# Sample rows of the values as one stacked operand, and gate logits from unsplit float32 x in four column groups

## The chip, the cores and the metric

The kernel runs on the 8 cores of one Trainium2 chip, one program on all of them with other data. The cores 0 to 3 are one die, the cores 4 to 7 the other. Each core has TensorE (matrix products, into PSUM), VectorE, ScalarE, GpSimd and SyncE, and its DMA queues bring weights from HBM to SBUF. The metric is the device time of the slowest core, in microseconds (us), the median of several executions. A profile shows one execution of its slowest core.

## The reference, cut to what matters

One layer of a streaming encoder for 512 prompt rows and 64 sample rows of width 1024. What the change touches is the first projection:

```python
h = rmsnorm(x, g_mix)                    # x: prompt (512 rows) and sample (64 rows)
z = h @ w_in                             # columns [pool u 512 | q 512 | k 512 | v 512 | gate 8]
v = z[..., 1536:2048]                    # attention values, also an output
logf = log_sigmoid(z[..., 2048:] + b_f)  # forget gate of 8 heads, an output
c_all = cumsum(concat([logf_hist, logf]))
o_fox = fox_attention(q, k_all, v_all, c_all[:, nh:], c_all, ...)  # logits + c[t] - c[s]
```

After it come the pooling mixer, the output projection, an attention into 256 memory rows, a feed-forward block with a short convolution, and a last norm. All arrays are float32.

## The kernel before

Every core computes keys, values and gate for all 576 rows (its own order of rows, padded), and the rest for its own 76 rows. Arrays lie with the features on the partitions, in `KT` = 8 blocks of 128; `T` = 576, `TP` = 512, `TS` = 64.

**Split products.** Where a product has to be exact to float32 in one pass per part, both sides are split in a high part rounded to `F32R` and a low part, the remainder: `x_hi`, `x_lo`, `w_hi`, `w_lo`. A product is then three: high by high, low x by high w, high x by low w. ScalarE makes the high parts (`copy`), VectorE the low ones (`minus`, `scaled_minus`). Plain float32 operands are used elsewhere; the profile shows two records for each such product.

**The weight stream.** `ORDER` lists all weights as units of 128 x 1024, which SyncE's queue loads in turn to slots (`w_raw`); a unit's slot comes free when TensorE has counted `weight_used` for the unit before in it. The units of the feed-forward block are used as plain float32 (`DIRECT`).

**TensorE's order** is written out by hand. First `WARM` = 30 products on a cleared tile. Then the value stage: four units `v` of two feature blocks each. For every block, five token tiles (four of 128 prompt rows, one of 64 sample rows) are the stationary side and 512 weight columns move past, into PSUM banks 0 to 4; the low parts by `w_lo` of both blocks follow at the unit's end (lines 717, 720 and 734). Within the last unit stand the statistics (lines 725 to 728): the squares' sums `ssq` against a matrix of 1/1024, once to get the mean squares along a row and then, by seven products of a single column, down a column for the four prompt tiles, the sample tile and two ranges of the core's own rows. Then `keys(0)`, the gate, the statistics of the memory, `keys(1)`, `queries` and `keys` by turns, the memory keys, and the attention. The gate (lines 762 to 773): weights `wf_split` with the high part in columns 0 to 7 and the low part in 32 to 39, so that one product with `x_hi` gives both and a second with `x_lo` the third; 16 products of 512 columns in bank 2 and 16 of 64 in bank 3.

Two later stages have small stationary sides: the sample attention (line 922) and the feed-forward block (`packed`, lines 1091 and 1097) send four products to the four groups of 32 array columns, whose outputs are PSUM partitions 0, 32, 64 and 96 on.

**The other engines.** ScalarE rounds x and the first weights by turns, then squares `x_raw` in place, copies the gate weights, rounds the memory rows, takes the roots after the statistics, and copies the values out of PSUM with each row's scale `col`. VectorE makes the low parts by turns with the weights', sums the squares, and after `keys(0)` turns the gate's PSUM rows to `z`:

```python
for out, r in ((z_min, slice(0, HEADS)), (z, slice(32, 40))):
    nc.vector.tensor_tensor(out[:, 0:TP], ps[r, 2, :], row[r, 0:TP], ALU.mult)
    ins = nc.vector.tensor_tensor(out[:, TP:T], ps[r, 3, 0:TS], row[r, TP:T], ALU.mult)
```

GpSimd clears tiles, waits for the last block of x, issues four small loads (`cache_logf`, `valid`, `late`, `x_own`), clears `ones` for the scans of the gate, and then makes the low parts of the keys (line 604) and copies of them.

Of the kernel before, what the change touches and what calls it, by code (L numbers as in the profile page):

```python
# [22 lines left out]
F32R = mybir.dt.float32r  # L23
# [161 lines left out]
def build(nc):  # L185
# [27 lines left out]
    with ctx:  # L213
# [94 lines left out]
        end_k = here[0]  # L308
        here[0] = region_k
# [66 lines left out]
        wf_split = place("wf_split", [P, KT, 40], F32R)  # L376
        here[0] = at["k_f32"]
        here[0] = at["v_sb"] + 10 * 1024
        q_tok = place("q_tok", [M, DPOOL])
        here[0] = at["k_f32"]  # L380
# [59 lines left out]
        warm = sem("warm")  # L440
# [140 lines left out]
        def _(pool):  # L581
# [8 lines left out]

            pool.wait_ge(x_landed[KT - 1], 16)
# [4 lines left out]
            pool.wait_ge(ssq_ready, 1)  # L596
# [14 lines left out]
            pool.wait_ge(v_ready, 5)  # L611
# [41 lines left out]
        def _(pe):  # L653
# [48 lines left out]
            for i in range(WARM):  # L702
                ins = mm(ps[0:40, 7, 0:KT * 40], wf_split[:, 0, :], wf_split[:].rearrange("p k h -> p (k h)"), start=True, stop=True)
            ins.then_inc(warm, 1)
            mean = const("mean")
            for u in range(4):

                n, spans = UNIT["v", u], [token_tile(t) for t in range(5)]
                for i in range(2):
# [11 lines left out]
                    if k == 6:  # L721
# [5 lines left out]
                        for i, first in enumerate([0, P, 2 * P, 3 * P, 4 * P, MAIN0, U0]):  # L727
                            ins = mm(ps[:, 6, 2 * TS + i:2 * TS + i + 1], ssq[:, first:first + P], mean[:, 0:1], start=True, stop=True)
                        ins.then_inc(stats_done, 1)
                pe.wait_ge(weight_lo_ready, n + 1)  # L730
                for i in range(2):
                    k = 2 * u + i
                    for t, span in enumerate(spans):
                        ins = mm(ps[0:span.stop - span.start, t, :], x_hi[:, k, span], w_lo[raw_slot(n)][:, HALVES[i]], start=False, stop=k == KT - 1)  # L734
# [27 lines left out]
            for b, cols in ((2, slice(0, TP)), (3, slice(TP, T))):  # L762
                for k in range(KT):

                    both = (ps[0:40, b, 0:cols.stop - cols.start], wf_split[:, k, :], x_hi[:, k, cols])
                    one = (ps[0:HEADS, b, 0:cols.stop - cols.start], wf_split[:, k, 0:HEADS], x_lo[:, k, cols])
                    if k < KT - 1:
                        mm(*both, start=k == 0, stop=False)
                        mm(*one, start=False, stop=False)
                    else:  # L770
                        mm(*one, start=False, stop=False)
                        ins = mm(*both, start=False, stop=True)
# [7 lines left out]
            pe.wait_ge(v_ready, 5)  # L780
# [446 lines left out]
        def _(act):  # L1227
# [32 lines left out]
            for k in range(KT):  # L1260
                act.wait_ge(x_lo_ready, k + 1)
                nc.scalar.activation(x_raw[:, k, :], x_raw[:, k, :], ACT.Square).then_inc(sq_ready, 1)
# [730 lines left out]
```

## Time and profile before

| | us |
|---|---|
| median of 3 executions (316.39 to 318.0) | 316.88 |
| the profiled execution | 315.74 |
| its span on the slowest core, core 1 | 314.2 |
| spans of the other cores of die 0 | 312.1 to 313.6 |
| spans of the cores of die 1 | 295.9 to 296.5 |
| TensorE busy, core 1 | 302.9 (96%) |
| VectorE / ScalarE / GpSimd busy | 157.2 / 138.2 / 45.0 |

The span runs from a core's first instruction to its last. PE is TensorE's products, PEld its loads of the stationary side, DVE VectorE, ACT ScalarE, POOL GpSimd, SP SyncE. A product's duration in the profile includes its way through the array, so neighbours overlap: what a product costs in a row of products is the distance of two starts. The granted clock is the share of TensorE's 2.4 GHz that the chip lets through. A line number can be that of a helper.

### The profile page before, as it was taken

What the parts mean: (1) busy time and instruction counts of PE and PEld (TensorE: products, weight loads), DVE (VectorE), ACT (ScalarE), POOL (GpSimd) and SP (SyncE); (2) the same over time, 40 slices, a digit from 0 to 9 for tenths busy, and PEclk for the clock granted to TensorE, in tenths of its full rate; (3) what the DMA queues carried; (4) which work ended last, traced back from release to release, by engine and by line L of the source; (5) the groups of instructions that cost most, each with busy time, mean ns of one, the idle gap of its engine ahead of it and who ended that gap; (6) DMA issues with size and microseconds to landing.
All of it is one profiled execution on the core that took longest, in us unless ns stands there. A gap on an engine that the chain in (4) does not pass through costs nothing.

```text
span 314.2 us, 6713 instructions; the slowest of 8 cores (295.9 to 314.2 us)
## 1 busy us (share of the span) xinstructions
PE 302.9 (96%) x2453; PEld 206.7 (66%) x2453; DVE 157.2 (50%) x275; ACT 138.2 (44%) x248; POOL 45.0 (14%) x79
## 2 busy tenths in 40 slices
PE   7899999999999999999999999799999999999992
PEld 5677787988988789888767677554443434446430
DVE  0778297798715545540597853793012404043303
ACT  2786365663534365551686856654013202012202
POOL 3021000541618111130000000023011010101100
PEclk9988778888888888888888999999999999999998
DMA  6999812043566999502999999899999999999901
GB/s 142 295 339 317 299 54 82 4 160 110 200 199 205 324 296 339 186 17 91 296 325 329 343 339 356 264 286 323 331 349 328 338 325 319 323 317 353 342 21 50
DMA packets 22783, 77.87 MB, mean 248 GB/s; under 512 B 3142, under 2 KB 3462, under 8 KB 22624
## 3 DMA queue, kind: packets, MB, share of 16 engines
q1 hardware_dynamic: 21456, 75.41, 73.4%
q0 software_dynamic: 1296, 2.03, 2.1%
q8 instruction: 20, 0.33, 0.4%
q14 instruction: 11, 0.09, 0.1%
HBM read 75.80 MB, written 1.33 MB: 245 GB/s over the span
## 4 chain that ended last, share of the span: by engine, by line
PE 93%; DMA 2%; ACT 2%; issue 1%; DVE 1%; SPq 0%; ACTq 0%; DVEq 0%
PE ps L663 23%; PE ps L1091 18%; PE ps L664 18%; PE ps L1097 9%; PE ps L720 4%; PE ps L717 3%; PE ps L734 3%; DMA w_raw<-stream 2%; PE ps L902 2%; PE ps L881 1%; PE ps L1129 1%; PE ps L922 1%; PE ps L873 1%; PE ps L850 1%; PE ps L892 1%
## 5 line engine op out<-in xcount | busy, mean ns | idle before, releaser
L1520 DVE TENSOR_TENSOR w_lo<-w_raw,w_hi 128x1024 fp32r<-128x1024 f32 x56 | 68.7, 1257 | 39.6 <-ACT w_hi L1232 39.3
L1232 ACT ACTIVATE w_hi<-w_raw 128x1024 fp32r<-128x1024 f32 (+1 forms) x57 | 56.3, 1035 | 2.6 <-DMA w_raw<-stream 2.4
L1091 PE MATMUL ps<-w_raw,xt 128*32 128x512 f32 (+1 forms) x384 | 46.8, 559 | 0.0
L1097 PEld LDWEIGHTS ps<-w_raw,xt 128*32 128x32 f32 x384 | 12.5, 110 | 25.3 <-issue 23.9
L1097 PE MATMUL ps<-w_raw,xt 128*32 128x256 f32 (+1 forms) x384 | 27.8, 361 | 0.0
L1091 PE MATMUL ps<-w_raw,hidden 128*32 128x512 f32 x176 | 22.9, 593 | 0.0
L1802 DVE TENSOR_TENSOR a_t<-a_t,cst 128x8 f32<-128x8 f32 (+1 forms) x12 | 1.4, 158 | 36.6 <-ACT a_t L1232 36.6
L664 PE MATMUL ps<-x_hi,w_hi 128*128 128x288 f32 x64 | 19.1, 320 | 0.0
L664 PE MATMUL ps<-x_lo,w_hi 128*128 128x288 f32 x64 | 19.0, 318 | 0.0
L664 PE MATMUL ps<-mem_hi,w_hi 128*128 128x256 f32 x64 | 18.1, 317 | 0.0
L1232 ACT ACTIVATE a_t<-ps 128x256 f32<-128x256 f32 (+3 forms) x12 | 2.8, 284 | 34.4 <-PE ps L1131 34.4
L664 PE MATMUL ps<-mem_lo,w_hi 128*128 128x256 f32 x64 | 17.4, 305 | 0.0
L1091 PEld LDWEIGHTS ps<-w_raw,xt 128*32 128x32 f32 x384 | 11.5, 110 | 7.2 <-issue 1.2
L650 POOL DMA_DIRECT2D conv_a<-ab_rest x12 | 6.2, 518 | 66.6 <-ACT ab_rest L1232 66.6
L664 PEld LDWEIGHTS ps<-mem_hi,w_hi 128*128 128x128 f32 x64 | 14.1, 220 | 2.0 <-issue 1.9
L1097 PEld LDWEIGHTS ps<-w_raw,hidden 128*32 128x32 f32 x176 | 5.7, 110 | 13.2 <-issue 13.2
L664 PEld LDWEIGHTS ps<-mem_lo,w_hi 128*128 128x128 f32 x64 | 14.2, 221 | 0.0
L664 PEld LDWEIGHTS ps<-x_hi,w_hi 128*128 128x128 f32 x64 | 14.0, 218 | 0.2
L664 PEld LDWEIGHTS ps<-x_lo,w_hi 128*128 128x128 f32 x64 | 14.0, 218 | 0.1
L663 PE MATMUL ps<-w_hi,mem_hi 128*128 128x512 f32 x32 | 13.9, 435 | 0.0
L717 PE MATMUL ps<-w_hi,x_hi 128*128 128x512 f32 (+1 forms) x40 | 12.0, 436 | 1.7 <-ACT w_hi L1232 1.7
L1097 PE MATMUL ps<-w_raw,hidden 128*32 128x256 f32 x176 | 13.5, 379 | 0.0
(321 smaller groups left out, 594.1 us busy)
## 6 DMA issues: line engine op xcount, KB each, us to landing
w_raw<-stream SPq DMA_DIRECT2D x133, 512.0 KB, 12.1
x_raw<-x_by_feature SPq DMA_DIRECT2D x8, 288.0 KB, 8.8
mem_raw<-mem_by_feature SPq DMA_DIRECT2D x1, 1024.0 KB, 19.1
cst<-constants SPq DMA_DIRECT2D x1, 969.5 KB, 14.7
w_raw<-stream SPq DMA_DIRECT2D x2, 256.0 KB, 4.9
cst<-constants SPq DMA_DIRECT2D x1, 344.0 KB, 20.2
x_own_sb<-x_own POOLq DMA_DIRECT2D x1, 304.0 KB, 8.3
g_main<-g_final_main POOLq DMA_DIRECT2D x1, 256.0 KB, 7.7
```

What stands on the lines that cost most here:

```text
L650: pool.dma_start(o_a[:, f0 * P + q * w:f0 * P + q * w + w], ab_rest[QUAD * q:QUAD * q + REST, c % 2, 0:w]).then_inc(a_stored[c % 2], 16)
L663: return mm(out, x, w, start=start, stop=stop, skip_group_check=shared) if moves else (mm(out, w, x, start=start, stop=stop, skip_group_ch ...
L664: mm(out, w, x, start=start, stop=stop, skip_group_check=shared))
L717: mm(ps[0:span.stop - span.start, t, :], x_hi[:, k, span], w_hi[hi_slot(n)][:, HALVES[i]], start=k == 0, stop=False)
L720: mm(ps[0:span.stop - span.start, t, :], x_lo[:, k, span], w_hi[hi_slot(n)][:, HALVES[i]], start=False, stop=False)
L734: ins = mm(ps[0:span.stop - span.start, t, :], x_hi[:, k, span], w_lo[raw_slot(n)][:, HALVES[i]], start=False, stop=k == KT - 1)
L850: ins = mm(ps[quadrant(j, 2 * MS_), 5 + u // 2, u % 2 * 256:u % 2 * 256 + 256], qs[:, j, :], w_raw[raw_slot(UNIT["ck", u])][:, j * 256:j * ...
L902: ins = mm(ps[0:MP_, 5, c], pt[:, h % 2, t, :], v_sb[:, t, c], start=t == 0, stop=t == 3)
L1091: ins = mm(ps[quadrant(q, QUAD), main, 0:w], x[:, q % 2 * QUAD:q % 2 * QUAD + QUAD], raw[:, c:c + w], start=first, stop=last, skip_group_c ...
L1097: ins = mm(ps[quadrant(q, QUAD), rest, 0:w // 2], x[:, WIDE:MX], raw[:, c:c + w // 2], start=first, stop=last, skip_group_check=True)
L1232: return nc.scalar.activation(out, x, ACT.Copy, scale=scale)
L1520: return nc.vector.tensor_tensor(out, x, f32(hi), ALU.subtract)
```

## The change

Two parts. The sample rows of the values: GpSimd copies the 64 sample rows of `x_hi` and of `x_lo` side by side to `x_samples`, 128 columns per feature block, which is one stationary operand against `w_hi`; the low half comes out on PSUM partitions 64 to 127 of bank 4, is scaled by ScalarE to `v_low`, and is added by VectorE. The single-column statistics of the sample tile are made twice, for partitions 0 to 63 and 64 to 127. The gate: the weights `w_gate` are multiplied with `g_mix` once, and x is used as loaded, in float32, with four groups of 144 rows in four groups of array columns; `x_raw` therefore has to stay, and the squares go to other places. The clearing of `ones`, which lies over `x_raw`, waits for the gate.

```diff
@@ -306,6 +306,11 @@
         end_k = here[0]
+        squares = []
+        for start, count in ((at["k_lo"], 4), (at["out_hi"], 2), (at["picks"], 1), (at["row"], 1)):
+            here[0] = start
+            squares += [place(f"square{len(squares) + i}", [P, T]) for i in range(count)]
+        assert at["square3"] + 4 * T <= end_k and at["square5"] + 4 * T <= at["out_lo"] + 4 * KT * M and at["square6"] + 4 * T <= at["junk"] + 4096 + 3648
         here[0] = region_k
@@ -374,9 +379,14 @@
         wf_split = place("wf_split", [P, KT, 40], F32R)
+        w_gate = place("w_gate", [P, KT, HEADS])
         here[0] = at["k_f32"]
         q_tok = place("q_tok", [M, DPOOL])
+        x_samples = place("x_samples", [P, KT, P], F32R)
+        assert here[0] <= end_v - 4096
+        here[0] = at["q_tok"]
+        v_low = place("v_low", [TS, DPOOL])
         here[0] = at["k_f32"]
@@ -437,7 +447,7 @@
         first_landed, first_hi_ready = sem("first_landed"), sem("first_hi_ready")
-        warm = sem("warm")
+        samples_stacked = sem("samples_stacked")
         ssq_ready, stats_done, root_ready = sem("ssq_ready"), sem("stats_done"), sem("root_ready")
@@ -588,12 +598,16 @@
+            for k in range(KT):
+                pool.wait_ge(x_lo_ready, k + 1)
+                nc.gpsimd.tensor_copy(x_samples[:, k, 0:TS], x_hi[:, k, TP:T])
+                nc.gpsimd.tensor_copy(x_samples[:, k, TS:P], x_lo[:, k, TP:T]).then_inc(samples_stacked, 1)
             pool.wait_ge(x_landed[KT - 1], 16)
             pool.dma_start(x_own[:], d_own).then_inc(own_landed, 16)
-            pool.wait_ge(ssq_ready, 1)
+            pool.wait_ge(gate_done, 1)
             nc.gpsimd.memset(ones[:], 1.0).then_inc(ones_ready, 1)
@@ -608,7 +622,7 @@
             nc.gpsimd.memset(qs[:], 0.0).then_inc(cleared, 1)
-            pool.wait_ge(v_ready, 5)
+            pool.wait_ge(v_ready, 6)
             pool.dma_start(o_vp, v_sb[P - OWN_P:P, 3, :]).then_inc(early_stored, 16)
@@ -700,12 +714,12 @@
             for i in range(WARM):
-                ins = mm(ps[0:40, 7, 0:KT * 40], wf_split[:, 0, :], wf_split[:].rearrange("p k h -> p (k h)"), start=True, stop=True)
-            ins.then_inc(warm, 1)
+                mm(ps[0:40, 7, 0:KT * 40], wf_split[:, 0, :], wf_split[:].rearrange("p k h -> p (k h)"), start=True, stop=True)
             mean = const("mean")
-                n, spans = UNIT["v", u], [token_tile(t) for t in range(5)]
+                n, spans = UNIT["v", u], [token_tile(t) for t in range(4)]
+                samples = slice(TP, T)
                 for i in range(2):
@@ -724,14 +738,19 @@
                         mm(ps[:, 6, TS:2 * TS], mean, ssq[:, TP:T], start=True, stop=True)
-                        for i, first in enumerate([0, P, 2 * P, 3 * P, 4 * P, MAIN0, U0]):
+                        for half in range(2):
+                            mm(ps[half * TS:half * TS + TS, 6, 2 * TS + 4:2 * TS + 5], ssq[:, TP:T], mean[:, 0:1], start=True, stop=True)
+                        for i, first in ((0, 0), (1, P), (2, 2 * P), (3, 3 * P), (5, MAIN0), (6, U0)):
                             ins = mm(ps[:, 6, 2 * TS + i:2 * TS + i + 1], ssq[:, first:first + P], mean[:, 0:1], start=True, stop=True)
                     for t, span in enumerate(spans):
-                        ins = mm(ps[0:span.stop - span.start, t, :], x_hi[:, k, span], w_lo[raw_slot(n)][:, HALVES[i]], start=False, stop=k == KT - 1)
+                        mm(ps[0:span.stop - span.start, t, :], x_hi[:, k, span], w_lo[raw_slot(n)][:, HALVES[i]], start=False, stop=k == KT - 1)
+                    pe.wait_ge(samples_stacked, k + 1)
+                    mm(ps[:, 4, :], x_samples[:, k, :], w_hi[hi_slot(n)][:, HALVES[i]], start=k == 0, stop=k == KT - 1, skip_group_check=True)
+                    ins = mm(ps[0:TS, 4, :], x_hi[:, k, samples], w_lo[raw_slot(n)][:, HALVES[i]], start=False, stop=k == KT - 1, skip_group_check=True)
                 ins.then_inc(weight_used, 1)
@@ -759,17 +778,10 @@
             pe.wait_ge(v_ready, 4)
-            for b, cols in ((2, slice(0, TP)), (3, slice(TP, T))):
-                for k in range(KT):
-
-                    both = (ps[0:40, b, 0:cols.stop - cols.start], wf_split[:, k, :], x_hi[:, k, cols])
-                    one = (ps[0:HEADS, b, 0:cols.stop - cols.start], wf_split[:, k, 0:HEADS], x_lo[:, k, cols])
-                    if k < KT - 1:
-                        mm(*both, start=k == 0, stop=False)
-                        mm(*one, start=False, stop=False)
-                    else:
-                        mm(*one, start=False, stop=False)
-                        ins = mm(*both, start=False, stop=True)
+            for k in range(KT):
+                for q in range(4):
+                    ins = mm(ps[q * QUAD:q * QUAD + HEADS, 2, 0:T // 4], w_gate[:, k, :], x_raw[:, k, q * T // 4:(q + 1) * T // 4], start=k == 0, stop=k == KT - 1,
+                             skip_group_check=True)
             ins.then_inc(gate_done, 1)
@@ -777,7 +789,7 @@
             keys(1)
-            pe.wait_ge(v_ready, 5)
+            pe.wait_ge(v_ready, 6)
             pe.wait_ge(root_ready, 2)
@@ -1259,11 +1271,9 @@
                 act.wait_ge(x_lo_ready, k + 1)
-                nc.scalar.activation(x_raw[:, k, :], x_raw[:, k, :], ACT.Square).then_inc(sq_ready, 1)
+                nc.scalar.activation(squares[k][:], x_raw[:, k, :], ACT.Square).then_inc(sq_ready, 1)
             act.wait_ge(cst_landed, 16)
             act.wait_ge(cleared, 1)
-            act.wait_ge(warm, 1)
-            copy(wf_split[:, :, 0:HEADS], const("wf").rearrange("p (k h) -> p k h", k=KT)).then_inc(small_hi_ready, 1)
             weights(5)
@@ -1278,9 +1288,9 @@
             act.wait_ge(weight_used, used("v", 3))
-            for t in range(5):
-                r = P if t < 4 else TS
-                copy(v_sb[0:r, t, :], ps[0:r, t, :], col[0:r, t:t + 1]).then_inc(v_ready, 1)
+            for t in range(4):
+                copy(v_sb[:, t, :], ps[:, t, :], col[:, t:t + 1]).then_inc(v_ready, 1)
+            copy(v_low[0:TS, :], ps[TS:P, 4, :], col[TS:P, 4:5]).then_inc(v_ready, 1)
@@ -1538,16 +1548,16 @@
             dve.wait_ge(sq_ready, 2)
-            link.after(nc.vector.tensor_tensor(ssq[:, 0:T], x_raw[:, 0, :], x_raw[:, 1, :], ALU.add))
+            link.after(nc.vector.tensor_tensor(ssq[:, 0:T], squares[0][:], squares[1][:], ALU.add))
             for k in range(2, KT):
                 dve.wait_ge(sq_ready, k + 1)
-                ins = nc.vector.tensor_tensor(ssq[:, 0:T], ssq[:, 0:T], x_raw[:, k, :], ALU.add)
+                ins = nc.vector.tensor_tensor(ssq[:, 0:T], ssq[:, 0:T], squares[k][:], ALU.add)
                 if k < KT - 1:
             dve.wait_ge(cst_landed, 16)
-            dve.wait_ge(small_hi_ready, 1)
-            minus(wf_split[:, :, 32:40], const("wf").rearrange("p (k h) -> p k h", k=KT), wf_split[:, :, 0:HEADS]).then_inc(small_lo_ready, 1)
+            nc.vector.tensor_tensor(w_gate[:], const("wf").rearrange("p (k h) -> p k h", k=KT), g_mix[:].unsqueeze(2).broadcast_to([P, KT, HEADS]),
+                                    ALU.mult).then_inc(small_lo_ready, 1)
             weights(5)
@@ -1580,21 +1590,23 @@
+            dve.wait_ge(v_ready, 5)
+            nc.vector.scalar_tensor_tensor(v_sb[0:TS, 4, :], ps[0:TS, 4, :], col[0:TS, 4:5], v_low[0:TS, :], ALU.mult, ALU.add).then_inc(v_ready, 1)
             weights(used("v", 3) + 5)
             dve.wait_ge(gate_done, 1)
-            for out, r in ((z_min, slice(0, HEADS)), (z, slice(32, 40))):
-                nc.vector.tensor_tensor(out[:, 0:TP], ps[r, 2, :], row[r, 0:TP], ALU.mult)
-                ins = nc.vector.tensor_tensor(out[:, TP:T], ps[r, 3, 0:TS], row[r, TP:T], ALU.mult)
+            for q in range(4):
+                r, c = slice(q * QUAD, q * QUAD + HEADS), slice(q * T // 4, (q + 1) * T // 4)
+                ins = nc.vector.tensor_tensor(z[:, c], ps[r, 2, 0:T // 4], row[r, c], ALU.mult)
             link.after(ins)
-            nc.vector.scalar_tensor_tensor(z[:], z[:], const("b_f", HEADS), z_min[:], ALU.add, ALU.add).then_inc(z_ready, 1)
+            nc.vector.tensor_scalar(z[:], z[:], const("b_f", HEADS), None, ALU.add).then_inc(z_ready, 1)
             dve.wait_ge(z_ready, 1)
             nc.vector.reciprocal(row_mem[:], row_mem[:]).then_inc(rms_ready, 1)
-            dve.wait_ge(small_hi_ready, 2)
+            dve.wait_ge(small_hi_ready, 1)
             minus(wp_lo[:], const("w_pool"), wp_hi[:]).then_inc(small_lo_ready, 1)
```

## Rows read from the trace of the kernel before

**Rows 1.** The spans of the cores, with each one's mean granted clock.

```profile
core 1: 314.2 us, clock 0.897
...
die 0 (median of its cores): 313.4 us, clock 0.898
die 1 (median of its cores): 295.9 us, clock 0.993
```

**Rows 2.** Shares of the chain that ended last, by engine, from the page.

```profile
PE 93%; DMA 2%; ACT 2%; issue 1%; DVE 1%; SPq 0%; ACTq 0%; DVEq 0%
```

**Rows 3.** Waits of TensorE: us in all, times, longest.

```profile
PE ps L1158 <- ACT sq_rest L1507: 1.8, 1, 1.8
...
PE ps L682 <- DVE mpt_lo L1520: 1.0, 1, 1.0
...
```

**Rows 4.** Timeline of TensorE, value stage: start, duration in us, line, operation.

```profile
9.09 1.40 PE L717 MATMUL ps<-w_hi,x_hi 128*128 128x512 f32 x5 [1.69 <-ACT w_hi L1232]
...
11.49 1.33 PE L717 MATMUL ps<-w_hi,x_hi 128*128 128x512 f32 x5
...
18.72 1.49 PE L717 MATMUL ps<-w_hi,x_hi 128*128 128x512 f32 x5
...
21.34 2.80 PE L734 MATMUL ps<-w_lo,x_hi 128*128 128x512 f32 x10
```

**Rows 5.** Timeline of TensorE, from the statistics to the first keys.

```profile
34.47 1.22 PE L725 MATMUL ps<-ssq,cst 128*128 128x512 f32 x2
35.52 0.37 PE L726 MATMUL ps<-ssq,cst 128*128 128x64 f32 x2
35.72 1.99 PE L728 MATMUL ps<-cst,ssq 128*128 128x1 f32 x14
37.57 1.93 PE L717 MATMUL ps<-w_hi,x_hi 128*128 128x512 f32 x5
...
41.42 2.98 PE L734 MATMUL ps<-w_lo,x_hi 128*128 128x512 f32 x10
44.23 0.32 PE L664 MATMUL ps<-x_hi,w_hi 128*128 128x288 f32 x1
```

**Rows 6.** Timeline of TensorE, first product of the gate and first behind it.

```profile
51.32 0.43 PE L768 MATMUL ps<-x_hi,wf_split 128*40 128x512 f32 x1
...
56.13 0.80 PE L775 MATMUL ps<-ssq_mem,cst 128*128 128x256 f32 x2
```

**Rows 7.** Timeline of TensorE, sample values and feed-forward stage.

```profile
119.10 1.25 PE L922 MATMUL ps<-w_raw,pts 128*20 128x128 f32 x32
120.28 0.78 PE L902 MATMUL ps<-v_sb,pt 128*66 128x64 f32 x8
...
227.00 1.04 PE L1091 MATMUL ps<-w_raw,xt 128*32 128x512 f32 x8
227.86 0.61 PE L1097 MATMUL ps<-w_raw,xt 128*32 128x256 f32 x8
```

**Rows 8.** Groups by line, one shape of the feed-forward stage: busy us, mean ns.

```profile
L1097 PE MATMUL ps<-w_raw,xt 128*32 128x128 f32 x64 | 3.2, 273 | 0.0
```

**Rows 9.** GpSimd's copies of 128 x 64: min/median/max ns.

```profile
L606 POOL COPY k_own<-k_f x4: 232/1230/1376, 58.7 to 95.9; 128x64 f32<-128x64 f32 x4
```

**Rows 10.** Timeline of VectorE, its first low part.

```profile
8.43 0.82 DVE L1523 SCALAR_TENSOR_TENSOR x_lo<-x_raw,g_mix_sb,x_hi 128x576 fp32r<-128x576 f32 x1 [8.43 <-ACT x_hi L1232]
```

**Rows 11.** Busy time of the engines in three stretches, granted clock, DMA share.

```profile
core 1: us, PE busy (x) PEld busy (x) DVE busy (x) ACT busy (x) POOL busy (x), PEclk, DMA share, GB/s
40.00:42.00 2.00, 2.00 (x6) 1.43 (x6) 2.00 (x1) 1.60 (x2) 0.00 (x0) 0.52 0.00 0
210.00:300.00 90.00, 90.00 (x1100) 40.09 (x1102) 25.32 (x101) 17.24 (x40) 9.27 (x18) 1.00 0.99 328
300.00:314.00 14.00, 7.95 (x100) 3.26 (x90) 2.70 (x6) 1.89 (x6) 0.00 (x0) 0.91 0.08 28
```

**Rows 12.** Wait of the DMA queue behind the last weight.

```profile
SPq L568 <- ACT y_rest_sb L1232: 26.5, 1, 26.5
```

## The prediction

> **What bounds the kernel now.** I read the spans of the cores first [rows 1]: the four cores of die 0 ran longer than those of die 1, at a granted TensorE clock of 0.90 on the mean against 0.99, and the program's time is that of the slowest, core 1. All times below are core 1's. Next the chain that ended last [rows 2]: 93% of it is TensorE, so what counts is TensorE's own work. Then what TensorE waits for [rows 3]. The view has five waits; of the two shown the one lies some 200 us in, the other behind the last weight, and the three left out lie before the first product or beside the first one shown. So from the first product until past the attention TensorE waits for nothing, and an instruction taken out there moves everything behind it forward by its pitch, as long as its inputs are there earlier too.
>
> The timeline of the value stage gives the pitch: ten products of 512 columns take 18.72 to 21.34, 0.262 us each, and in the first unit ten take 9.09 to 11.49, 0.240 each [rows 4]. Between them the clock granted to this die falls; its mean over the span is 0.90 [rows 1]. The statistics run from 34.47 to 37.57 [rows 5], the gate from 51.32 to 56.13 [rows 6]: 4.81 us.
>
> **The change, part by part.** *Values.* Before, each of the 8 feature blocks gives 15 products: 5 token tiles by 3 (high by high, low by high, high by low). After, the 4 prompt tiles still take 12, and the sample rows 2 (the stacked operand, and high by low): 14. That is 8 products of 512 columns less, 2 in the first unit at 0.240 and 6 at 0.262: 0.48 + 1.57 = 2.05 us saved. The bounds are 1.92 and 2.10 (all at one pitch or the other). The stacked operand has 128 columns to load in place of 64, as the prompt tiles have already at the same pitch.
>
> *Statistics.* One single-column product of 128 tokens goes, two of 64 come. Seven now take 35.72 to 37.57, 1.85 us, 0.264 each [rows 5]. One more costs between 0 (if each half costs half) and 0.26; I take 0.13.
>
> *Gate.* 32 products over two banks go: 4.81 us [rows 6]. In their place stand 32 plain float32 products of 144 columns, four at a time on four groups of 32 array columns. No row shows this shape, but two stages run float32 in four column groups. In the sample values, 16 products of 128 columns (32 records; each float32 product has two) take 119.10 to 120.28, 1.18 us for 2048 columns [rows 7]. The gate has 32 x 144 = 4608 columns: 1.18 x 4608 / 2048 = 2.66 us. From below: in the feed-forward stage four products of 512 columns take 227.00 to 227.86, 0.86 us [rows 7] for the same 2048 columns at a granted clock of 1.00 [rows 11]: 0.86 x 2.25 = 1.94, which the gate, on a die held lower at its time, can hardly reach; the bound is 1.9. From above: the products of 128 columns of that stage are busy for 3.2 us over 64 records, 0.050 each [rows 8]; 64 records of 144/128 the width give 3.6 us, too much because neighbours overlap. I take 2.66, the nearest row in width and time, so 2.15 saved.
>
> Do the four groups really overlap? One float32 product of 512 columns on the whole array takes 34.47 to 35.52, 1.05 us [rows 5], so one of 144 would take 0.295, and 32 in a row 9.45 us; four in 0.86 us is full overlap [rows 7]. The Trainium skill, "TensorE: Matmul & The Clock Gate", section "Measured speedup vs the span model", states 2.38 times for three column groups. Carried to four groups in proportion (3.17 times) that is an estimate of 2.98 us for the gate and 0.3 us less gain. The rows show full overlap, and the sum goes by them.
>
> *Work off TensorE.* ScalarE loses a small copy of the gate weights; its squares go to other buffers at the same size. VectorE exchanges a small subtraction for a small product, makes the gate rows in four pieces of 144 columns, and gains one add of 64 x 512 from PSUM for the sample values; it stands behind the cumulative sum of the cache, and TensorE asks for it only after the second block of keys. All this hides behind TensorE's full queue; uncovered, the new add would be about what a low part of 576 columns takes, 0.82 us [rows 10]. In GpSimd's queue 16 copies of 128 x 64 come ahead of four DMA issues (cache forget values, the mask, the late row, the own rows). Four copies of that shape took from 0.23 to 1.38 us, 1.23 in the median [rows 9], so the 16 take 3.7 to 22 us. At the dear end: the first low part is ready at 8.43 + 0.82 = 9.25 [rows 10], four copies end at 14.8, and TensorE, from 9.09 [rows 4], asks for the second stacked block after 26 products of 0.240, at 15.3. From there two copies (2.8 us) face 14 products (3.7 us), so the queue only gains, and the four issues leave from about 31 us on, for data that is read first by the cumulative sum, behind the value stage. The clearing of the ones for the scan now waits for the gate, ahead of the low parts of the keys in the same queue: the first use of either by TensorE is in the attention.
>
> *The sum.* 2.05 + 2.15 - 0.13 = 4.07 us off the span of 314.2: 310.1. The profiled execution took 315.74 us, 1.5 over its span, and the median of the runs shown is 316.88. So 316.88 - 4.07 = **312.8 us**. The bounds of the terms give 1.92 + 1.21 - 0.26 = 2.9 and 2.10 + 2.91 = 5.0 us: 311.9 to 314.0.
>
> *Does the gain reach the end?* The weight stream is the only other candidate: from 210 to 300 us its share is 0.99 beside a TensorE that is never idle [rows 11]. But behind 300 us the share is 0.08 with TensorE busy for 7.95 us more [rows 11], and the queue's last wait, 26.5 us for the first result [rows 12], begins when the last weight is issued, before 314.2 - 26.5 = 287.7. So the stream ends some 7 us ahead of the last product, more than 4.1, even if it did not move; and it does move, as its slots are freed by TensorE.
>
> **Rivals.** (a) *A stretch of low clock less, or more.* Behind the single-column statistics core 1's granted clock was 0.52 (40 to 42 us), near the 1.2 GHz level [rows 11]; the ten products from 37.57 to 41.42 took 3.85 us instead of 2.62, 1.2 us lost [rows 5]. If the changed stage does not fall so on the slowest core: 311.6. If the new gate, with only 8 columns of each group in use, brings one more such fall: 314.0. Against the second: the feed-forward stage keeps 1.00 in the same column groups [rows 11]; but it fills all 32 columns.
>
> (b) *GpSimd paces the value stage.* Each copy would stretch to the VectorE instruction beside it. The Trainium skill, "SBUF — State Buffer", section "Who interferes with whom", says that a VectorE instruction with two SBUF inputs and a GpSimd one that reads SBUF exclude each other; the low parts are of that kind, and the spread of the copies, 0.23 to 1.38, fits [rows 9]. From 1.51 us a copy on, the fourth is late for TensorE at 15.3 us, and each further 0.1 us costs 0.4. At 2.0 us, more than any row has, the loss is 2.0: 314.8. All gain is gone at 2.5 us a copy.
>
> (c) *The gate's groups run one after another*, the rival on the other side. Then the gate takes 9.45 us instead of 4.81: 4.64 - 2.05 + 0.13 = 2.7 us more, 319.6. The kernel is slower as soon as the overlap is under 9.45 / (4.81 + 1.92) = 1.4. The rows of four overlapping groups speak against it [rows 7]; for it speaks only that the stationary side has 8 columns here.
>
> (d) *The gain is given back*, at the stream or at a wait that no row of today shows: 316.9, no change.
>
> **How the numbers follow.** The forecast, 311.9 to 314.0 by its own bounds, gets 0.60. (a) gets 0.12 for the lower and 0.08 for the higher time, (b) 0.06, (c) 0.05, (d) 0.09. Half a per cent, about what a measurement here can tell from no change, is 1.6 us, so 315.3 to 318.5 counts as the same. The forecast, most of (a) and a third of (b) lie below 315.3: faster 0.80; (d), the rest of (b) and a little of (a): same 0.14; (c) and a bad (d): slower 0.06. The range of 8 in 10 reaches over (a) and part of (b): 311.0 to 315.8.
>
> **What would show it.** Right: TensorE's value stage ends about 2 us earlier (first keys near 42.3 instead of 44.23 [rows 5]) with 112 products of 512 columns; the gate is 64 records in 1.9 to 3.6 us, followed at once by the memory statistics; all later stages shift by about 4 us with their durations unchanged. Wrong: a wait of TensorE for a GpSimd copy in the value stage; a gate near 9 us; a granted clock near the 1.2 GHz level behind the gate; a new wait for the stream in the feed-forward stage.

## The result, and the profile after

| | us |
|---|---|
| changed kernel, median of 5 executions (312.22 to 312.88) | 312.55 |
| kernel before, beside it, 5 executions (316.15 to 318.0) | 316.87 |
| ratio, with its 95% interval | 0.988 (0.985 to 0.992) |
| profiled execution, and its span on the slowest core, core 5 | 312.22 / 310.7 |

The forecast was 312.8 us. The medians lie 4.3 us apart; the ratio, which is formed of a part of the executions, gives 3.7 us (2.4 to 4.9). The cores of the profiled execution:

```profile
core 0: 310.3 us, clock 0.897
...
core 2: 295.2 us, clock 0.997
...
core 4: 310.6 us, clock 0.895
core 5: 310.7 us, clock 0.892
...
core 7: 293.1 us, clock 0.994
```

Cores 0, 1, 4 and 5 now do what cores 0 to 3 did before [rows 1]: their granted clock is 0.81 from some 14 to 17 us on, and 1.00 again behind 176 us. Such cores are called held below; the program ends with them. Which are held changes from one execution to the next, and in some later comparisons there were executions with none (296 us in place of 312); times below are set only against times of their own kind.

The timeline of TensorE on core 5, from the first product to the gate (start, duration in us, line, operation):

```profile
8.78 1.17 PE L731 MATMUL ps<-w_hi,x_hi 128*128 128x512 f32 x4 [0.56 <-ACT w_hi L1244]
...
13.54 0.42 PE L752 MATMUL ps<-w_hi,x_samples 128*128 128x512 f32 x1
13.79 0.43 PE L753 MATMUL ps<-w_lo,x_hi 128*64 128x512 f32 x1
...
32.44 1.22 PE L739 MATMUL ps<-ssq,cst 128*128 128x512 f32 x2
33.48 0.37 PE L740 MATMUL ps<-ssq,cst 128*128 128x64 f32 x2
33.78 0.30 PE L742 MATMUL ps<-cst,ssq 128*64 128x1 f32 x4
34.02 1.76 PE L744 MATMUL ps<-cst,ssq 128*128 128x1 f32 x12
...
49.49 2.55 PE L783 MATMUL ps<-x_raw,w_gate 128*8 128x144 f32 x64
51.97 0.81 PE L787 MATMUL ps<-ssq_mem,cst 128*128 128x256 f32 x2
```

The gate is one row of 64 records, 2.48 us to the next start, in place of 4.81 [rows 6]. The first keys start at 42.30 (44.23 before [rows 5]). TensorE's waits on this core are the old ones with new line numbers, and the one new name in the timeline, `x_samples`, is waited for nowhere:

```profile
PE ps L1170 <- ACT sq_rest L1517: 1.8, 1, 1.8
PE ps L717 <- POOL ssq L596: 1.6, 1, 1.6
PE ps L696 <- DVE mpt_lo L1530: 1.0, 1, 1.0
PE ps L731 <- ACT w_hi L1244: 0.6, 1, 0.6
PE ps L677 <- DVE mo_lo L1530: 0.4, 1, 0.4
```

Laid side by side by stage starts on the two slowest cores (core 1 before, core 5 after):

| stretch | before | after | change |
|---|---|---|---|
| span's start to the first product | 9.09 | 8.78 | -0.31 |
| first product to the statistics | 25.38 | 23.66 | -1.72 |
| statistics to the first keys | 9.76 | 9.86 | +0.10 |
| first keys to the gate | 7.09 | 7.19 | +0.10 |
| gate | 4.81 | 2.48 | -2.33 |
| memory statistics (56.13, 51.97) to the memory queries (171.31, 167.19) | 115.18 | 115.22 | +0.04 |
| memory queries to their output weights (202.64, 199.12) | 31.33 | 31.93 | +0.60 |
| from there to the end | 111.56 | 111.58 | +0.02 |

So 4.1 us were gained when the memory queries began, and 3.5 were left behind them. The granted clock says why (us, busy time and number of TensorE, its loads, VectorE, ScalarE, GpSimd, then clock, DMA share, GB/s). Core 1 before:

```profile
174.00:176.00 2.00, 2.00 (x9) 1.29 (x8) 2.00 (x2) 1.92 (x5) 0.00 (x0) 0.83 0.97 324
176.00:178.00 2.00, 2.00 (x10) 1.24 (x9) 1.60 (x4) 1.99 (x3) 0.00 (x0) 1.00 1.03 363
```

Core 5 after:

```profile
12.00:14.00 2.00, 2.00 (x10) 1.56 (x9) 1.09 (x2) 1.53 (x3) 0.66 (x4) 0.96 0.89 306
14.00:16.00 2.00, 2.00 (x9) 1.58 (x9) 1.71 (x3) 1.51 (x3) 0.87 (x3) 0.81 0.98 293
...
38.00:40.00 2.00, 2.00 (x6) 1.61 (x5) 2.00 (x1) 1.67 (x2) 0.00 (x0) 0.50 0.11 43
...
174.00:176.00 2.00, 2.00 (x9) 1.25 (x8) 2.00 (x3) 1.65 (x3) 0.00 (x0) 0.81 1.02 348
176.00:178.00 2.00, 2.00 (x10) 1.26 (x9) 2.00 (x3) 0.12 (x1) 0.00 (x0) 0.94 0.91 305
```

The clock rises at nearly the same time in both (by the means of these windows at 175.8 and 176.6 us), though the work is 4.1 us further on in the changed kernel. Some 4 us more of the memory queries are done at 0.81, with a product every 0.262 us, and not at 1.00, with one every 0.232. By these pitches a microsecond saved ahead of the rise is worth 0.89; the traces give 3.52 / 4.12 = 0.85. The rest is the rise itself, which came 0.8 us later on this core: 4.12 - 0.11 x (4.12 + 0.8) = 3.6.

### The profile page after: what moved, and what is told of

It is laid out like the page before. It is cut to its first block, busy times and chain, and to the rows that moved or that the text cites. A ratio compares the mean times of both kernels' runs of the same rounds, so it can differ in the third digit from the quotient of the medians.

```text
span 310.7 us, 6796 instructions; the slowest of 8 cores (293.1 to 310.7 us)
## 1 busy us (share of the span) xinstructions
PE 300.5 (97%) x2479; PEld 206.6 (67%) x2479; DVE 156.9 (50%) x276; ACT 138.2 (44%) x247; POOL 50.0 (16%) x95
## 4 chain that ended last, share of the span: by engine, by line
PE 93%; ACT 2%; DMA 1%; issue 1%; DVE 1%; SPq 0%; ACTq 0%; DVEq 0%
PE ps L677 23%; PE ps L1103 19%; PE ps L678 18%; PE ps L1109 9%; PE ps L750 3%; PE ps L734 3%; PE ps L731 3%; PE ps L914 2%; DMA x_raw<-x_by_feature 1%; PE ps L893 1%; PE ps L1141 1%; PE ps L783 1%; PE ps L934 1%; PE ps L885 1%; PE ps L862 1%
## 5 line engine op out<-in xcount | busy, mean ns | idle before, releaser
L677 PE MATMUL ps<-w_hi,mem_lo 128*128 128x512 f32 x32 | 13.4, 419 | 0.0
```

What stands on the lines that cost most here:

```text
L677: return mm(out, x, w, start=start, stop=stop, skip_group_check=shared) if moves else (mm(out, w, x, start=start, stop=stop, skip_group_ch ...
```

## The experiments

The theory: both parts take work from TensorE's path, the gate's groups overlap, GpSimd's copies are hidden, and what is lost behind 167 us is lost to a clock that rises by time (theory A in most expectations). Rivals: the clock follows the work, or its rise goes by its own fall and not by the span's start; the copies or the groups do pace TensorE; or something else gave the gain.

**One part alone.** The two parts of the change were put on the kernel before, each by itself. The values alone:

```diff
+                    mm(ps[:, 4, :], x_samples[:, k, :], w_hi[hi_slot(n)][:, HALVES[i]], start=k == 0, stop=k == KT - 1, skip_group_check=True)
+                    ins = mm(ps[0:TS, 4, :], x_hi[:, k, samples], w_lo[raw_slot(n)][:, HALVES[i]], start=False, stop=k == KT - 1, skip_group_check=True)
```

> The stacked sample rows alone; the gate stays as before (split, 32 products in two banks). Theory A (an instruction taken out of TensorE's queue counts, but the granted clock of the slowest cores rises at 175 to 176 us after the start whatever work is then due, so a gain made while the clock is lower is worth about 0.85 of itself at the end): first keys at about 42.3 us instead of 44.2, gate still 4.8 us, 1.9 us gained in the stage and 1.6 at the end: 315.2 us. Theory B (the clock rises with the work, the gain is worth its whole): 315.0 us, and the clock rises about 2 us earlier than before. Rival (the whole gain comes from the gate): 316.9.

314.38 us, 315.92 for the kernel before beside it, ratio 0.994 (0.992 to 0.996): 1.9 us of 316.9 (1.2 to 2.6). The gate alone, with the squares in new places:

```diff
+                    ins = mm(ps[q * QUAD:q * QUAD + HEADS, 2, 0:T // 4], w_gate[:, k, :], x_raw[:, k, q * T // 4:(q + 1) * T // 4], start=k == 0, stop=k == KT - 1,
+                             skip_group_check=True)
```

> The gate from unsplit float32 x in four column groups alone; the sample rows stay as before. Theory A: gate about 2.5 us instead of 4.81, 2.3 gained in the stage, 2.0 at the end: 314.9 us. Theory B: 314.5. Both: first keys unchanged, and the gains of this run and of the values alone add up to that of the whole change. Rival (the values bring the whole gain): 316.9.

314.19 us, ratio 0.993 (0.989 to 0.997): 2.2 us. One of its nine executions took 337.66 us: cores 6 and 7 had a mean granted clock of 0.81 over spans of 336 us, which leaves no room for a long stretch at 1.00, so there the rise did not come, or hardly. It was not profiled, and why is not known. The traces agree with the parts: the gate takes 2.48 us in the second (51.09 to 53.57) and 4.81 in the first, and the way from the first product to the statistics 23.70 in the first and 25.40 in the second. The two sum to 4.1 us, beside the whole change's 3.7 (2.4 to 4.9); by the medians it is 1.5 and 1.7, beside 4.3. Within that noise each part does its share alone; the times can't tell A from B, whose numbers lay 0.2 and 0.4 us apart.

**The gate in one column group.** All of the change, but the 32 float32 products of the gate go to one group of 32 columns, in two banks.

```diff
-            for k in range(KT):
-                for q in range(4):
-                    ins = mm(ps[q * QUAD:q * QUAD + HEADS, 2, 0:T // 4], w_gate[:, k, :], x_raw[:, k, q * T // 4:(q + 1) * T // 4], start=k == 0, stop=k == KT - 1,
+            for q in range(4):
+                for k in range(KT):
+                    ins = mm(ps[0:HEADS, 2 + q // 2, q % 2 * T // 4:(q % 2 + 1) * T // 4], w_gate[:, k, :], x_raw[:, k, q * T // 4:(q + 1) * T // 4], start=k == 0, stop=k == KT - 1,
```

> The whole change, but the four groups of 144 tokens go to the same 32 array columns, one after another (outputs side by side in two banks). If the four groups' overlap is what makes the unsplit gate cheap: gate 9.5 us (32 x 0.295) instead of 2.5, 7 us more up to the attention. Theory A (clock rises at 175 to 176 us in any case): 0.85 of it at the end, 318.5 us. Theory B (clock rises with the work, some 7 us later): 319.6. If the columns of a product set its time and grouping does nothing: gate 2.5 us and 312.6.

319.01 us, ratio 1.010 (1.007 to 1.012). On its slowest core, core 3:

```profile
50.55 9.62 PE L783 MATMUL ps<-x_raw,w_gate 128*8 128x144 f32 x64
60.10 0.81 PE L787 MATMUL ps<-ssq_mem,cst 128*128 128x256 f32 x2
```

9.55 us without the overlap, 2.48 with it: 3.85 times. That is rival (c), priced at 9.45, and it loses the whole gain. The same trace is a test of the clock, as its memory queries begin at 175.31, 8.1 us behind the changed kernel's:

```profile
174.00:176.00 2.00, 2.00 (x12) 1.56 (x11) 2.00 (x2) 1.80 (x2) 0.00 (x0) 0.81 1.06 358
176.00:178.00 2.00, 2.00 (x10) 1.27 (x9) 1.35 (x4) 1.32 (x3) 0.00 (x0) 0.91 1.00 328
```

The rise is where it was, between 176 and 178 us. A gate 7.07 us longer cost this core 5.8 us from the first product to the end (317.8 - 10.08 against 310.7 - 8.78).

Two other cores of this run show that the rise has no fixed time from the span's start either. Cores 0 and 1 kept a clock of 1.00 past the gate, and only then were held. Core 0:

```profile
56.00:58.00 2.00, 2.00 (x17) 2.00 (x16) 1.61 (x7) 0.68 (x1) 0.58 (x2) 1.00 0.10 24
58.00:60.00 2.00, 2.00 (x15) 1.90 (x14) 2.00 (x3) 1.97 (x2) 0.00 (x0) 0.89 0.00 0
...
174.00:176.00 2.00, 2.00 (x10) 1.22 (x9) 2.00 (x3) 1.05 (x2) 0.00 (x0) 0.81 1.04 297
176.00:178.00 2.00, 2.00 (x12) 1.41 (x11) 1.57 (x2) 0.00 (x0) 0.00 (x0) 0.81 0.98 340
...
220.00:222.00 2.00, 2.00 (x28) 0.78 (x24) 0.00 (x0) 0.00 (x0) 0.00 (x0) 0.98 1.03 314
```

The fall came at 58.8 and the rise at 220.3 us, some 161 us later, in the feed-forward stage; on core 1 it was 58.6 and 220.1. On all 36 held cores that were profiled the rise came 159.1 to 163.5 us behind the core's own fall. The other 34 fell at 13.4 to 17.8 us, so they rose at 174.8 to 177.4. "By time", here and below, is therefore time from the fall. Why a core falls, or falls late, no run shows.

**How far GpSimd is from pacing.** Each block's pair of copies was made five times over and closed by a last one (the old second copy, not shown).

```diff
-                nc.gpsimd.tensor_copy(x_samples[:, k, 0:TS], x_hi[:, k, TP:T])
+                for _ in range(5):
+                    link.after(nc.gpsimd.tensor_copy(x_samples[:, k, 0:TS], x_hi[:, k, TP:T]))
+                    link.after(nc.gpsimd.tensor_copy(x_samples[:, k, TS:P], x_lo[:, k, TP:T]))
```

> GpSimd makes eleven copies for each feature block in place of two, each waiting for the one before, to see where GpSimd begins to pace the value stage. In the changed kernel a copy alone takes 0.23 us and one that starts beside a VectorE instruction with two inputs up to 0.85; a block's pair was ready 2.5 us or more ahead of its product. Theory A (the copies are hidden because of this slack alone): eleven copies take 3.0 to 3.6 us a block, the second block's stand at 15.8 us in place of 12.7, TensorE waits some 0.7 us for them there and little or nothing at the later blocks, and the time is 0.5 to 1.5 us over the changed kernel's: 313 to 314. Theory B (GpSimd and VectorE hold each other up over the whole stage): copies of 0.7 us on the mean, 62 us for the eight blocks, VectorE's low parts late as well, and a time above 330 us.

325.18 us, 13 over the changed kernel's 312: neither. A had the place, and missed the size by far. The waits of TensorE on core 1:

```profile
PE ps L754 <- POOL x_samples L606: 11.7, 3, 6.7
```

and GpSimd on the same core:

```profile
8.94 1.04 POOL L605 CAST x_samples<-x_lo 128x64 fp32r<-128x64 f32 x1
10.11 0.60 POOL L604 CAST x_samples<-x_hi 128x64 fp32r<-128x64 f32 x1
...
12.47 0.24 POOL L604 CAST x_samples<-x_hi 128x64 fp32r<-128x64 f32 x1
12.84 1.28 POOL L605 CAST x_samples<-x_lo 128x64 fp32r<-128x64 f32 x1
```

The eleven copies of the first block take 7.4 us, not the 3.0 to 3.6 expected, since so many of them meet VectorE: 12.84 to 14.12 lies over a low part of the weights from 12.80 to 14.03. VectorE's own instructions keep their 0.82 and 1.23 us; GpSimd alone gives way, so B's late low parts did not come. In the changed kernel the same thing happens to one copy a block at most:

```profile
11.43 0.69 POOL L603 CAST x_samples<-x_hi 128x64 fp32r<-128x64 f32 x1 [1.94 <-DVE x_lo L1533]
12.07 0.23 POOL L604 CAST x_samples<-x_lo 128x64 fp32r<-128x64 f32 x1
```

Here the first copy ends at 12.12 beside VectorE's two low parts (10.50 to 12.03), the second, alone, takes 0.23. The second block is ready at 12.30 and used at 15.11: 2.8 us of slack, the least of the blocks. In this run core 1's clock rises at 175.0 us, with the memory queries not begun until 179.35.

**The row of single-column products.** Core 5's clock is 0.50, the 1.2 GHz level, from 37 to 40 us, behind the sixteen records of one column at 33.78 to 35.64. Before, core 1 had the same fall two microseconds later [rows 11]; in windows of 1 us it costs 1.3 us in both. In this run each single-column product stands behind one of the eighth block's products of 512 columns:

```diff
+                        if k == 7:
+                            one_sum(t)
```

> The whole change, with the eight single-column statistics products issued one by one between the eight prompt products of the last feature block instead of in a row. If the fall of the granted clock to about 0.5 between 36 and 40 us follows from the unbroken row of single-column products: clock 0.81 there on every slow core, the ten products behind take 2.6 us instead of about 4, first keys 1.3 us earlier, 311.4 us. If it follows from something else (the float32 products of the row sums, or the time alone): clock about 0.5 again and 312.5 us.

312.23 us (311.58 to 313.8), ratio 0.989 (0.981 to 0.997): by the time alone, not to be told from the changed kernel. By the trace, the fall is gone on both held cores, and the stage to the first keys takes 32.42 us in place of 33.52. On the cores that are not held TensorE now waits 1.9 us for ScalarE's `col` (0.4 in the changed kernel), and three of them show a stretch at 0.50 behind that wait, from 57.0 to 60.7 us. Each single column costs its 0.27 us still, the two of 64 rows 0.4 each. So in the next run they are one product, with the sample rows' sums written twice by VectorE (lines against the run before); the changed kernel ran beside it.

```diff
-                        sums += [(slice(half * TS, half * TS + TS), 4, slice(TP, T)) for half in range(2)]
+                    link.after(nc.vector.tensor_tensor(ssq[:, T:T + TS], ssq[:, TP:T], squares[k][:, TP:T], ALU.add))
```

> The single-column statistics stand one by one between products of 512 columns, and the sample tile's is one product of 128 columns, because VectorE writes the sample rows' sums twice. From the first product to the first keys the changed kernel took 33.5 us, with 1.3 us lost in a stretch at a granted clock of 0.50 behind the single-column products; with all eight of them spread the stage took 32.4, and the two products of 64 cost 0.4 each there, the others 0.27. Theory A (the fall of the clock is brought on by the row of single-column products, and what is saved ahead of 176 us is worth 0.85 at the end): no fall below 0.81, the stage 32.0 to 32.2 us, the time 1.1 us under the changed kernel's, 311.4. Theory B (the fall comes from something else in that place, or what is saved is given back): the stage 33.2 us or more, the time within 0.3 us of the changed kernel's.

> The changed kernel as it is, to stand beside the next run. Both theories: about 312.5 us, and TensorE's granted clock goes from 0.81 to 1.00 at 175 to 177 us on the held cores, as in all six kernels profiled so far.

With held cores 310.97 us (7 executions) against the changed kernel's 311.53 (3) and 315.96 before (9); with none held 297.88 (5) against 296.10 (3) and 298.60 (7). Half the gain expected on held cores, and a loss of 1.8 us on the others. The profile, of an execution with none held, names the loss; waits of TensorE on core 5:

```profile
PE ps L677 <- ACT col L1319: 1.7, 1, 1.7
```

The queries need the roots of the memory rows, and ScalarE makes them behind the roots of the statistics and the copies of the values, which now start later. Hence the next run, with the statistics one block earlier (lines again against the run before):

```diff
                     pe.wait_ge(x_hi_ready, k + 1)
+                    if k == 6:
+                        pe.wait_ge(cst_landed, 16)
+                        pe.wait_ge(ssq_ready, 1)
...
-                        if k == 7:
+                        if k == 6:
                             one_sum(t)
...
-                    if k == 6:
-                        pe.wait_ge(cst_landed, 16)
-                        pe.wait_ge(ssq_ready, 1)
```

> As the run with the sample sums written twice and the single-column products spread, but one feature block earlier: the statistics stand ahead of the seventh block, and its products have the seven single columns between them. They end some 0.5 us earlier than the changed kernel's, where they ended 2.5 us later before. Theory A (the row of single-column products brings the fall of the clock on held cores, and on the cores at full clock the spread version lost because ScalarE's roots came late): held cores have no fall below 0.81, the stage from the first product to the first keys is 32.0 to 32.3 us on them, the time 310.5 to 311.3; on a core at full clock TensorE's wait for the roots is 0.5 us at most, as in the changed kernel, and executions with no held core take 296.0 to 296.5 us. Theory B (the clock or the roots answer to something else): a fall below 0.81 comes back, or an execution with no held core takes 297.3 to 298.0 us as in the spread version.

> The changed kernel as it is, to stand beside the next run. Both theories: 311.3 to 312.9 us where some core is held at a granted clock of 0.81 until 175 us, 296.0 to 296.5 where none is.

With held cores 311.36 and 311.48 us, beside 312.37 (5) for the changed kernel and 316.34 (7) before; with none held 296.58 (4), beside 296.02 (1) and 298.50 (4). In the profile the stage to the first keys takes 31.67 and 32.13 us on the held cores 0 and 4. None of the four held cores has a fall below 0.81, and TensorE waits 0.4 us for the roots on core 2, which is not held. On the other three that are not held it waits 0.7 to 1.2 us for something new: it reaches the sums of squares before VectorE has them. A holds in its mechanism, and each time is a little over its range. On held cores this order gives 0.9 us against the changed kernel, with two executions behind that, and is level with the run before it (both some 5 us under the kernel before); on the others it is no better than the changed kernel.

**A late start.** 110 products of warming up, not 30, move the first product by some 10 us.

```diff
-WARM = 30
+WARM = 110
```

> 110 products of warming up in place of 30 ahead of the first product of the values; nothing of the computation is changed. The first product comes some 8 to 12 us later, and the time is longer by about that. Theory A (the rise of the granted clock from 0.81 to 1.00 stands at a time of its own, 175 to 177 us from the span's start, and not at a place in the work): the rise is still at 175 to 177 us, where the work is now 8 to 12 us behind, so the delay costs 1.1 to 1.2 times itself less what the warming up takes at a higher clock. Theory B (the rise follows a place in the work, the queries' memory part): the rise is at 184 to 188 us. Theory C (it follows the fall to 0.81 by a fixed time): fall and rise move by the same.

> The late start again, as the first look fell on an execution with no held core: 306.6 us there, 10.5 over the changed kernel's 296.1 in that state, with the first product 10.7 us later. On held cores, theory A (the clock rises at a fixed time, 175 to 177 us after the span's start, so a delay shortens the slow part of the work): each us of delay costs some 0.85 us, 9 us in all, 320.5 to 321.5 us; the factor of 1.1 to 1.2 put down for the first look had it upside down. Theory B (the rise goes with the work or with the first product): the rise is at 186 us, and the delay costs its full 10.5 us, 322 to 323 us.

306.64 us, and 306.70 (4 executions) the second time, against 296.0 to 296.4 for the changed kernel with no held core. Neither run says anything on the rise, for none of the five had a held core, where the changed kernel had them in 8 of 12 beside them (3 of 6, not the four of the next expectation, and 5 of 6). Theory C of the first expectation, a rise some 160 us behind the fall, is what cores 0 and 1 of the run with one column group show above. The last run asked whether a longer warming up keeps cores from being held.

```diff
-WARM = 30
+WARM = 60
```

> 60 products of warming up in place of 30 ahead of the first product; nothing of the computation is changed. With 110 all five executions left every core at full clock (306.6 to 306.8 us), where the changed kernel beside them had held cores in four of six and in five of six (about two in three, counting both). 80 products more cost 10.5 us, so 30 more cost 3.9: 300.0 us with no held core, and 311.5 to 312.3 plus 0.85 x 3.9 = 314.8 to 315.6 with one. Theory A (a longer warming up keeps the chip from holding cores): all executions, or all but one, near 300.0 us. Theory B (the five were chance, or it takes more than 60): held cores in about half of the executions or more, at 314.8 to 315.6 us.

299.43 us in five executions (299.29 to 299.61), none with a held core, on a chip where the kernel before beside it had four to eight of them in each of nine (316.24): ratio 0.946 (0.942 to 0.949). Its cores:

```profile
core 0: 297.4 us, clock 0.993
core 1: 296.9 us, clock 0.997
...
core 7: 297.7 us, clock 0.994
```

and TensorE's start on core 4:

```profile
1.64 11.39 PE L717 MATMUL ps<-wf_split 128*40 128x320 f32 x60 [1.64 <-POOL ssq L596]
12.87 1.10 PE L731 MATMUL ps<-w_hi,x_hi 128*128 128x512 f32 x4
```

The first product comes 4.1 us later than on core 5 of the changed kernel, and the whole kernel ends 13 us earlier: A. Where no core is held, the 30 products cost 3.3 us (299.43 against 296.1). What in them does this is not shown. The warming up now reaches the first product, where core 5 of the changed kernel had an idle 0.56 us ahead of it; but that alone does not decide, as cores 0 and 1 of the run with slow copies had no such idle with 30 products, and were held. The later start was not tried apart from the products.

## Why the prediction was right, and where it was not

*Values: 2.05 us forecast, 1.72 measured on core 5, and 2.0 to 2.1 with the clock's fall at the same time.* Core 5 was held from 13.6 us, core 1 before from 16.6. In between a product costs 0.263 us and not 0.235; 3 us hold some 11 products, so 0.3 us of the gain were hidden by it. On cores 0 and 1 of the same profile, which fell at 16.4 and 16.6 us, the stage took 23.30, 2.08 less than before; on core 3 of the run with one column group, which fell at 16.8, 23.41, or 1.97 less.

*Statistics: +0.13 forecast, +0.10 measured* (3.20 against 3.10 us).

*Gate: 2.66 us forecast, 2.48 measured.* The term was sized a little too high. The price by column of the row it was scaled from does not hold at 144 columns; the row of 512 columns comes nearer. At 0.81 it took 1.06 us (216.86 to 217.92 on core 0 of the run with one column group), and 1.06 x 2.25 = 2.39. The overlap held at 8 columns of a group, too: 3.85 times, of four at most. The prediction's estimate by the Trainium skill, "TensorE: Matmul & The Clock Gate", section "Measured speedup vs the span model", was 3.17 times for four groups in proportion; 3.85 was measured, and the measurement decides.

*GpSimd hidden: right*; rival (b) is there as a mechanism and costs nothing. The rule of the Trainium skill, "SBUF — State Buffer", section "Who interferes with whom", agrees with the trace: a copy beside a VectorE instruction with two inputs ends with it (0.69 us), alone it takes 0.23. At 1.51 us a copy TensorE was to begin to wait; the eleven copies of the first block amount to 3.7 us a copy, and it waited 11.7 us.

*Rival (a): neither.* The fall to 0.50 was on the slowest core before and after, at the same 1.3 us, so it cancels. That is in part luck: before, two of the four held cores had it, after, all four. The gate brought no new fall: 0.81 from 48 to 54 us on core 5.

*"All later stages shift by about 4 us with their durations unchanged": this step failed.* It held to 167 us (4.12). Then the clock, which on core 5 rose at 176.6 us, 163 us behind its own fall and whatever the work had reached, took 0.6 back; the sum had no term for it. The span is 3.5 us shorter, and 3.2 without the 0.31 by which the first product happened to come earlier; the sum had 4.07. That 312.8 lies within 0.3 us of the median is closer than the working deserves: the span gained 3.5 us, the ratio gives 3.7 (2.4 to 4.9), the medians 4.3.

*Rival (d) is true where no core is held.* There the change gives 2.5 us (298.60 to 296.10). The value stage and the gate give their share (first product to statistics 23.32 to 21.59 and gate 4.25 to 2.08 us, core 5 before and core 3 after), but two waits come in on core 3, which core 5 before had not:

```profile
PE ps L678 <- DVE mk_f L1645: 0.6, 1, 0.6
...
PE ps L677 <- ACT col L1311: 0.4, 1, 0.4
```

At full clock TensorE reaches the queries before ScalarE has the roots of the memory rows (memory statistics to queries 7.95 us, 7.31 before). On a held core the same stretch takes 8.27, and 8.25 before: its slower TensorE covers the roots. Of the 3.9 us that the two stages save at full clock, 1.3 are lost again from the memory statistics to the memory queries (103.09 us before, 104.43 after).

## What to carry to other kernels

Take work off the engine that never waits, and price it by the pitch of its neighbours: that came out within 0.35 us a term. Then ask of each stage behind it whether its speed hangs on the work or on the time; a gain ahead of a rise in clock that comes by time is worth less. And before tuning by 1%, look at the granted clock of every core, not of the slowest alone: where cores are held, 30 more warming-up products were worth some 13 us more, three times this change.

## What the runs showed of the hardware that was not expected

- Cores were held at a granted clock of 0.81 in pairs (0 and 1, 2 and 3, and so on), none, some or all of the four, changing from one execution to the next. On the 36 held cores that were profiled, in eight kernels, the rise came 159.1 to 163.5 us behind the core's own fall, with TensorE busy at the rise. 34 of them fell at 13.4 to 17.8 us and rose at 174.8 to 177.4, with memory queries that began anywhere from 164.9 to 179.4; the two that fell at 58.6 and 58.8 rose at 220.1 and 220.3. In one execution, of 337.66 us, cores 6 and 7 had 0.81 on the mean of the whole. The Trainium skill, "TensorE: Matmul & The Clock Gate", section "Part 1: The HAM clock gate", has such a limiter take a whole die to 13/16 (0.81) and hold it while the load lasts; the level agrees, the pairs and the rise under an unbroken load do not, and the measurement decides.
- With 60 or 110 warming-up products none of ten executions had a held core. With 30, all executions on one chip had (53 of 53), and of all kernels on the other some two of three (42 of 66).
- A stretch at 0.50 (1.2 GHz) followed the row of single-column products on 18 of 28 held cores and on no other; with a product of 512 columns between each two it was on none of the six held cores that were profiled. Why ten of the 28 were spared is not shown.
- A TensorE idle for 6.7 us, waiting for the copies, went on at 0.50 (24 to 26 us), and was back at 0.81 at 28 us.
- Float32 products of 8 columns by 144 rows in four column groups overlap almost fully: 32 in 2.48 us, 9.55 in one group, both at 0.81.
